# Order of the first loads and products in a decoder layer on 8 cores: the second scale chunk ahead of the second key half and the gate weights

**Profile.** One profiled execution on the slowest core, in us unless ns is written; L12 is line 12 of the kernel. 1 busy time (PEld: TensorE's weight loads), 2 busy tenths in 40 slices (PEclk: granted clock), 3 DMA queues, 4 the chain that ended last, 5 costly groups with the idle time before them and its releaser, 6 DMA issues.

```text
span 567.1 us, 10451 instructions; the slowest of 8 cores (559.4 to 567.1 us)
## 1 busy us (share of the span) xinstructions
PE 537.2 (95%) x3844; PEld 465.0 (82%) x3844; DVE 273.9 (48%) x648; ACT 150.3 (27%) x353; POOL 28.3 (5%) x23
## 2 busy tenths in 40 slices
PE   6699989999999999999999999999896999999995
PEld 5367657776788678889988888879896999999995
DVE  2346467949665136731665665653404334443004
ACT  2245602422300300003542424236226211112001
POOL 0100425000000000005000000000000000000000
PEclk9899989999999999999999999998997999999998
DMA  6988074340321014228953445334865598888871
GB/s 187 225 238 285 10 222 154 113 180 1 150 75 67 8 65 159 75 74 291 311 181 137 178 159 202 127 131 158 287 226 187 177 322 295 282 281 289 291 259 40
DMA packets 17873, 100.64 MB, mean 177 GB/s; under 512 B 2824, under 2 KB 3228, under 8 KB 7840
## 3 DMA queue, kind: packets, MB, share of 16 engines
q1 hardware_dynamic: 17088, 97.84, 51.3%
q0 software_dynamic: 720, 2.12, 1.3%
q10 hardware_dynamic: 16, 0.02, 0.0%
HBM read 98.30 MB, written 1.67 MB: 176 GB/s over the span
## 4 chain that ended last, share of the span: by engine, by line
PE 86%; DMA 4%; DVE 4%; issue 3%; ACT 2%; DVEq 0%; SPq 0%; ACTq 0%
PE ps L575 25%; PE ps L690 15%; PE ps L1254 7%; PE ps L728 5%; PE ps L729 5%; PE ps L730 5%; DMA w_raw<-weights 4%; PE ps L602 4%; PE ps L1032 3%; PE ps L1226 2%; PE ps L991 1%; PE ps L901 1%; PE ps L915 1%; PE ps L1185 1%; PE ps L633 1%
## 5 line engine op out<-in xcount | busy, mean ns | idle before, releaser
L575 PE MATMUL ps<-h,w_raw 128*128 128x134 f32 x640 | 73.5, 277 | 0.0
L575 PEld LDWEIGHTS ps<-h,w_raw 128*128 128x128 f32 x640 | 73.4, 189 | 0.0
L575 PE MATMUL ps<-ho,w_raw 128*128 128x134 f32 x448 | 56.0, 284 | 0.0
L575 PEld LDWEIGHTS ps<-ho,w_raw 128*128 128x128 f32 x448 | 54.1, 194 | 0.9 <-issue 0.5
L729 PE MATMUL ps<-w_raw_lo,x_hi 128*128 128x512 f32 x128 | 50.4, 393 | 0.0
L1629 DVE SCALAR_TENSOR_TENSOR ada_part<-w_raw,vec,ada_part 128x256 f32<-128x256 f32 x112 | 48.7, 508 | 0.1
L690 PE MATMUL ps<-x_hi,w_hi 128*128 128x512 f32 x128 | 44.5, 429 | 2.2 <-ACT x_hi L1305 2.1
L690 PE MATMUL ps<-x_lo,w_hi 128*128 128x512 f32 x128 | 40.3, 404 | 1.2 <-DVE x_lo L1649 1.2
L690 PE MATMUL ps<-x_hi,w_lo 128*128 128x512 f32 x128 | 41.0, 402 | 0.0
L1254 PE MATMUL ps<-g_ff,w_raw 128*128 128x134 f32 x352 | 40.4, 277 | 0.0
L1254 PEld LDWEIGHTS ps<-g_ff,w_raw 128*128 128x128 f32 x352 | 40.3, 190 | 0.0
(11 more groups left out here) (344 smaller groups left out, 825.0 us busy)
## 6 DMA issues: line engine op xcount, KB each, us to landing
w_raw<-weights SPq DMA_DIRECT2D x85, 1024.0 KB, 6.6
x<-x_prefix SPq DMA_DIRECT2D x8, 514.0 KB, 7.7
w_raw<-weights SPq DMA_DIRECT2D x4, 512.0 KB, 6.2
xo<-x_own SPq DMA_DIRECT2D x1, 536.0 KB, 7.1
y<-y SPq DMA_DIRECT2D x2, 268.0 KB, 2.3
state<-state_C POOLq DMA_DIRECT2D x1, 512.0 KB, 12.2
C_prompt<-C_out SPq DMA_DIRECT2D x1, 258.0 KB, 6.5
C_sample<-C_outs SPq DMA_DIRECT2D x1, 258.0 KB, 6.9
```

The source lines that it names most:

```text
L575: mm = pe.matmul(out, w[:, k, :], rhs[:, k, :], start=(k == 0), stop=(k == kt - 1), skip_group_check=True)
```

**Timings so far.**

| what | before |
|---|---|
| median of 3 runs | 569.05 us (567.28 to 571.12) |
| the profiled execution | 568.67 us |
| span of its slowest core (core 2) | 567.1 us |
| spans of the 8 cores | 559.4 to 567.1 us |
| TensorE matmul busy (PE) | 537.2 us, 95% of the span |
| VectorE (DVE) / ScalarE (ACT) / GpSimd (POOL) busy | 273.9 / 150.3 / 28.3 us |
| chain that ended last | PE 86%, DMA 4%, DVE 4%, issue 3%, ACT 2% |

**Reference program.**

```python
def adaln_terms(c, w_ada, b_ada):
    ada = jnp.einsum('bd,de->be', c, w_ada) + b_ada
    return jnp.split(ada[:, None, :], 6, axis=-1)

def layer_forward(x, c, p, lam_init, past_k, past_v, C0, n0, m0, conv0):
    shift1, scale1, gate1, shift2, scale2, gate2 = adaln_terms(c, p['w_ada'], p['b_ada'])
    h = rms_norm(x, p['g_pre_mix']) * (1.0 + scale1) + shift1
    z = jnp.einsum('btd,de->bte', h, p['w_in'])
    mq, mk, mv, mo, mif, dq, dk, dv, gm, gd = split_columns(z)
    ...
```

**Modification.** On SyncE, the second scale chunk is issued right behind x tile 1, the gate weights behind x tile 2, and the waits ahead of x tile 3 and the third scale chunk are exchanged. TensorE multiplies and turns the chunk's rows ahead of the second key tile's steps and the gates' steps, with four products of ones ahead of the rows and four behind them. ScalarE copies the rows before it makes the second key tile's high half, and makes that of the gate weights after `x_hi` of tile 2. VectorE finishes the scale columns before it makes the second key tile's low half.

```diff
@@ sync
             half_of(("scale", 0), 1)
             sp.wait_ge(*x_piece(0))
             load_x(1)
-            sp.dma_start(wif[:], d_wif).then_inc(wif_loaded, 16)
+            load("scale", 1)
             sp.wait_ge(half_loaded["kv", 0], 16)
             half_of(("kv", 0), 1)
-            sp.wait_ge(*loaded("scale", 0))
-            load("scale", 1)
             sp.wait_ge(*x_piece(1))
             load_x(2)
+            sp.dma_start(wif[:], d_wif).then_inc(wif_loaded, 16)
+            sp.wait_ge(*loaded("scale", 1))
+            load_x(3)
             sp.wait_ge(*loaded("kv", 0))
-            load_x(3)
-            sp.wait_ge(*loaded("scale", 1))
             load("scale", 2)
             sp.wait_ge(*x_piece(2))
             load_x(4)
@@ tensor
             key_low(0, 1)
+            warm(4)
+            rows("scale", 1)
+            warm(4)
+            turn_rows("scale", 1)
+            pe.wait_ge(*V.after("w_lo", 1))
+            key_step(1, 0)
+            key_step(1, 1)
             pe.wait_ge(*G.after("wif_lo"))
             gates_step(0)
             gates_step(1)
-            rows("scale", 1)
-            pe.wait_ge(*V.after("w_lo", 1))
-            key_step(1, 0)
-            turn_rows("scale", 1)
-            key_step(1, 1)
             for k in range(2, KT):
@@ scalar
             square(1)
-            act.wait_ge(wif_loaded, 16)
-            act.activation(wif_halves[:, :, 0:P // 2], wif[:], ACT.Copy).then_inc(*A.step("wif_hi"))
+            row_copy("scale", 1)
             key_hi(1)
-            row_copy("scale", 1)
             for k in range(2, KT):
                 high(k)
+                if k == 2:
+                    act.wait_ge(wif_loaded, 16)
+                    act.activation(wif_halves[:, :, 0:P // 2], wif[:], ACT.Copy).then_inc(*A.step("wif_hi"))
@@ vector
             low(1)
-            key_lo(1)
             add_square(1)
             for i in range(1, KT // 2):
                 ada_cols("scale", i)
+                if i == 1:
+                    key_lo(1)
```

**Estimate beforehand.** TensorE was taken as the bound from tile 2's product on; that product would start at 32.5 to 33.5 us instead of 33.75, some 0.7 us earlier, carried to the end: 568.2 us, range 566.0 to 570.6.

**Effect.** The edit cost 0.68% of the run time.

The changed kernel takes 573.68 us (median of 5 runs, 571.92 to 574.24), the kernel before in the same runs 568.83 us (567.21 to 571.12). The ratio is 1.0068, with a 95% interval of 1.0040 to 1.0097: slower by 0.7%. The profiled execution took 572.49 us. The times and ratios of the experiments are those of undisturbed executions (medians where there is a ratio); where an experiment has no ratio, only two of its executions were undisturbed, and both times are given.

The account below looks back on a forecast made before the run.

Parts of the forecast that it names:

- TensorE is the bound from the product of tile 2 on, so only its start counts.: First 34 us of core 2: TensorE waits for loads, then is busy 9.00 us of 9.00 from tile 2's product on.
- The baseline: tile 2's product started at 33.75 us before.: Core 2 before the change: chunk rows began at 27.21 us, x tile 2 landed by 28.57, its product started at 33.75.
- After the change, tile 2's product starts at 32.5 to 33.5 us, 15.4 to 16.4 us after `x_hi` of tile 1.: Core 2: key steps done by about 30 us, gate weights at 31.0, gate steps add 1.5 to 2.5; some 0.7 earlier.
- The gate weights become the last arrival.: Loads of core 2: gate weights land at 28.5 us; high half 0.6 and GpSimd's subtraction 1.84 make them ready at 31.0.
- The chunk lands sooner by its place in the list, at 22.2 us, and the key half at 24.7: Loads at an estimated 200 bytes per ns: chunk at about 22.2 us, key half 24.7 (21.67 before), x tile 2 27.2.
- The products of ones cost nothing and may hold the clock.: TensorE around the chunk's rows: the eight runs of ones lie in waits, cost nothing and may hold the clock.
- The strongest way to the other side, 571 us by gate weights landing late.: Gate weights land at 31 us or later, gate steps end at 35.7, kernel takes 571 us; no chance of its own.

**Why the prediction was wrong.**

The prediction was 568.2 us (566.0 to 570.6), a gain of 0.7 us, with a chance of 0.94 for a time within 1%. Measured were 573.68 us and a ratio of 1.0068: within 1%, but slower, and outside the range.

**The main cause.** The second key tile's halves and its two steps were put behind the rows of the scale chunk, where nothing covers them. Before, TensorE did one key step while ScalarE copied the rows and the other while `x_hi` of tile 2 was made, and took tile 2 up 0.1 us after it was ready. With this one move made alone in the kernel before, the kernel took 574.19 us against 570.48, ratio 1.0055 (1.0021 to 1.0088), and the time from `x_hi` of tile 1 to the first product of tile 2 rose from 13.57 to 17.61 us (mean of 8 cores); the whole change raises it to 17.07. With the loads put back in the changed kernel, the same time was 19.68 us, so the new order of the loads is not the cause.

The traces split the loss into order and clock, by cores on which TensorE ran at full clock from the chunk's rows to tile 2. There this took 4.95 us before, 7.02 with the key tile's move alone, and 9.06 in the changed kernel: 2.1 us for the key tile, 1.8 for the four gate products that now stand there too, 0.2 for the second four ones. As a mean of the 8 cores this part, from the rows to tile 2, took 5.22 us before and 10.54 after: of the 5.3 more, 4.1 are order and 1.2 half clock. The rows began 1.8 us sooner, which leaves 3.5. The gates are no loss on balance: with their load and their products put back ahead of the rows in the changed kernel, the rows began 2.5 us later, the time from `x_hi` of tile 1 to tile 2 stayed at 17.02 us, and the kernel took 573.63 us, ratio 1.0060 (1.0033 to 1.0088).

Point by point:

- *TensorE is the bound from the product of tile 2 on, so only its start counts.* Right. From that product to the end of the gate products it took 24.80 us before and 24.71 after, and from there to the end of the span 507.15 and 507.02 (means of the 8 cores).
- *The baseline: tile 2's product started at 33.75 us before.* This is one of the two steps that failed and put the number off. The number is that of core 2, which was the latest of the 8 in that execution: its chunk's rows began 10.12 us after `x_hi` of tile 1, on the other cores 7.35 to 8.53. The mean start was 31.7 us. The forecast of 32.5 to 33.5 us on core 2 is 15.4 to 16.4 us after its `x_hi` of tile 1; set against the mean of 13.57, it would itself have said slower by 1.8 to 2.8 us.
- *After the change, tile 2's product starts at 32.5 to 33.5 us, 15.4 to 16.4 us after `x_hi` of tile 1.* The second step that failed and put the number off: the sum for this start was mis-sized; it was 17.07 us as a mean and 21.12 on core 2. The chain itself was named (rows, turn, scale, key steps, gate steps, one after another). Short in it were the rows, which began 6.5 us in and not 5.1 (on six of the 8 cores the chunk had landed and the ones stood in front of them), and the key steps' pace: on core 2 they ran at half clock, 5.3 us from 29.59 to 34.85, against 2.9 us at full clock (28.32 to 31.19 on core 4).
- *The gate weights become the last arrival.* Wrong, though it is not what put the number off. On core 2 GpSimd had their low half ready at 30.23 + 1.28 = 31.51 us, and TensorE came to them at 34.85, when its key products were done. On all 8 cores they were ready 0.9 to 3.3 us before TensorE came to them. With the key halves made ahead of the row copy in the changed kernel TensorE did wait for them, 1.00 to 1.68 us on seven cores.
- *The chunk lands sooner by its place in the list, at 22.2 us, and the key half at 24.7.* Right: on core 2 SyncE, which waits for them, went on at 23.08 and 24.39 us. The rows began 1.8 us sooner as a mean and `x_hi` of tile 2 was ready 2.0 us sooner. It was worth nothing, since more work than that now stood behind the rows. With the chunk loaded earlier in the kernel before and the engines' order left alone, the time was 570.56 us against 570.48, ratio 0.9997 (0.9978 to 1.0015).
- *The products of ones cost nothing and may hold the clock.* About right in the sum, not in the way: the ones stood in front of rows whose chunk was there, and without them the rows began 1.7 us sooner; but 0.2 us was left at tile 2's product, because rows and key steps then ran at half clock.
- *The strongest way to the other side, 571 us by gate weights landing late.* The time came out on that side, by another mechanism: the gate weights were in time.

The clock: on core 2 of the changed kernel the granted clock was 0.50 in the window of 22 to 31 us, the lower of its two levels, 1.2 GHz. TensorE had waited 2.41 us for `x_hi` of tile 1, which had waited for its load, and then 1.16 us for its `x_lo`; a pair of products took 0.71 us between the two waits and 1.19 us behind the second. The Trainium skill, page "TensorE: Matmul & The Clock Gate", section "Loop structure matters more than you think", says that a loop with a long wait for a DMA between its products leaves TensorE cold, at its lower clock. The trace agrees in kind: the products slow down behind those waits, and are back at 0.66 us a pair at 35.70 us, when TensorE had been busy without a break since 29.59.

What stays open: why the clock fell behind the rows on some cores and not on others. In the changed kernel four of the 8 ran key products at 1.05 us a pair or more, before only core 2 did, and with the key tile's move alone seven; no run held the clock and kept the order. The parts of the sum above come from one execution of each kernel.

**What to carry to other kernels.**

When a load or a scale is brought forward, list what the engine did while it waited for it: that work has to go somewhere, and if it goes behind the thing that was waited for, it is added to the path in full, and perhaps at the lower clock (the two key steps took 2.9 us at full clock and 5.3 on core 2). Here 2.0 us were won on the input and 5.5 us of TensorE's own backlog put in front of it. And take the baseline of a marker from all cores: the slowest core of one execution can owe its place to a late load, here 3.1 us above the mean in the very stretch that was changed.

**What the runs showed of the hardware.**

- The cores of one execution differ in when loads land: x tile 1 was taken up between 16.41 and 19.66 us of the span before, and for the chunk TensorE then waited 2.24 us on one core, 0.50 and 0.63 on two others and not at all on five. With the key half issued behind the chunk in the kernel before, TensorE waited 2.71 us for it on one core and not at all on another. The Trainium skill, page "DMA: Bandwidth & Descriptors", section "Queues, rings and completion order", says that descriptors of a ring are taken in order while completion is not bound to that order. Here two loads issued in turn landed in turn: on core 2 of the changed kernel SyncE, held by the chunk (issued at 10.64 us), went on at 23.08, and then, held by the key half (issued at 11.16), at 24.39.
- GpSimd's subtraction for the gate weights took 1.84 us before (19.87 to 21.71 us on core 2, with VectorE's `x_lo` beside it from 19.29 to 20.58) and 1.28 after, with nearly nothing beside it (30.23 to 31.51); there `x_lo`, begun at 31.13, took 1.47 us, and 1.28 when alone. In both cases the one that began second took longer and the first did not. That the overlap is the reason is read from these durations only and was not tried by itself.
